# Modulation vectors: feature sums moved from TensorE to VectorE, weight loads spread over the dense blocks

## The chip, the cores and the metric

One core of one Trainium2 chip. The time is device microseconds of one execution, from the start to the end of the program; smaller is better. All arithmetic is float32. Products use a split: each operand is cut into a high part in a reduced float32 format and a low part (the rest), and three products of the parts replace one.

## The reference, cut to what matters

The program is two transformer blocks on 256 rows of 1024 features. The second block scales and shifts its rows with vectors that come from two condition vectors, `c` (for the latent rows) and `c_ctx` (for the context rows):

```python
def ada_params(cvec, w, b):            # w: 1024 x 9216
    m = jax.nn.silu(cvec) @ w + b
    return m.reshape(cvec.shape[0], N_ADA, 1, D_MODEL)   # N_ADA = 9 parts of 1024

def modulate(x, shift, scale):
    return x * (1 + scale) + shift
```

The first block (a delta-rule layer, a gated feed-forward, attention, a second gated feed-forward) doesn't use these nine parts. The second block uses parts 0 to 4 of both vectors and parts 5 to 8 of `c` alone.

## The kernel before, in words

Weights come from HBM in pieces of 1 MB into `raw`, a ring of three slots that one SyncE queue fills in the order of the list `LOADS`. A load waits until the piece three places earlier is released. For a weight piece ("cut") ScalarE makes the high part (`cut_hi`, L400) and VectorE the low part (`cut_lo`, L406); that subtraction releases the slot. Both parts have rings of three as well, so that the cut for step j + 3 is made behind step j of TensorE. Each engine's program is written out by hand, in a fixed order.

The order of the work is: the delta-rule layer (`g_qkv`, `g_z`; then the "unit" stage L1335 to L1418, the levels L1452 to L1523, first and second block), its output product `g_out`, a layer norm with turning (L675, L682), the feed-forward `up0` (22 steps) and `down0` (11 steps), a norm, `m_qkv` (12 steps), attention over 8 heads (L1936 to L1961), `m_out`, a norm, `up1`/`down1`, then the second block: `up2`/`down2` and `up3`/`down3` (context and latent rows), the mixing layer, `w_out`, `up4`/`down4`.

In an `up` step VectorE adds the low sums (L911, L913), multiplies (L916), makes the low part of the hidden rows (L905) and then the cut. ScalarE copies the sums (L879, L881), casts (L874), applies SiLU (L885) and then makes its half of the cut.

The modulation matrix is 36 pieces ("chunks") of 256 rows by 1024 columns, four to a part. They pass through the same ring, but uncut. TensorE multiplies them as plain float32: a stationary tile of 32 columns holds SiLU of the two vectors in columns 0 and 1 and zeros elsewhere, and four groups of 32 columns work side by side.

```python
    ADA_IN_FRONT = {("g_out", 3): range(0, 12), ("up0", 2): range(12, 15), ("m_qkv", 2): [15],
                    ("m_qkv", 3): [16], ("m_qkv", 5): [17], ("m_qkv", 7): [18], ("m_qkv", 9): [19],
                    ("m_out", 2): range(20, 28), ("up1", 2): range(28, 31), ("up1", 4): [31],
                    ("up4", 2): range(32, 36)}
```

The products of a chunk (`ada_chunk_pe`, L2102) stand: 0 to 4 in the unit stage, 5 to 7 between the levels, 8 to 11 in the second block, 12 to 14 around the turning behind `g_out`, 15 before that behind `down0`, 16 to 19 after steps 2, 4, 6 and 8 of `m_qkv`, 20 to 27 in attention, 28 to 30 around the turning behind `m_out`, 31 in `up1`, 32 to 35 around the turning behind `w_out`. When a part is complete, ScalarE copies its row out of PSUM (L2133), TensorE turns it into columns (L2113), and VectorE adds the bias (L2140).

Of the kernel before, what the change touches and what calls it, by code (L numbers as in the profile page):

```python
# [19 lines left out]
ALU = mybir.AluOpType  # L20
# [27 lines left out]
TAKES_OVER = {  # L48
    "ln_diag": ("exp_s", 1),
# [39 lines left out]
for _name, _width in [("ident", 128), ("ones", 128), ("level", 2 * 128), ("lev32", 5 * 32), ("id32", 32), ("uf", 128), ("ub", 128), ("causal", 384),  # L89
                      ("rope", 64), ("sel", 4 * 128), ("cd", 128), ("nsd", 128)]:  # L90
    _add_table(_name, _width)
# [3 lines left out]
def shape_tables():  # L95
# [24 lines left out]
    t["cd"], t["nsd"] = np.cos(th) / np.sqrt(P), -np.sin(th) / np.sqrt(P)  # L120
    table = np.zeros((P, N_TABLE), np.float32)
# [31 lines left out]
def build(nc, A, out):  # L153
# [168 lines left out]
    for c, (q, j) in enumerate(CUTS):  # L322
# [5 lines left out]
        if q.evicted:  # L328
# [10 lines left out]
            else:  # L339
# [5 lines left out]
    ADA_IN_FRONT = {("g_out", 3): range(0, 12), ("up0", 2): range(12, 15), ("m_qkv", 2): [15],  # L345
                    ("m_qkv", 3): [16], ("m_qkv", 5): [17], ("m_qkv", 7): [18], ("m_qkv", 9): [19],
                    ("m_out", 2): range(20, 28), ("up1", 2): range(28, 31), ("up1", 4): [31],
                    ("up4", 2): range(32, 36)}
# [32 lines left out]
    def load_stream(sp):  # L381
        sp.dma_start(x0[:, 1, :], A["x"][0, P:T, :]).then_inc(S("x_in1"), 16)
        for r, (q, j) in enumerate(LOADS):
            if r >= RING:
                last, i = LOADS[r - RING]
                if last is ada_w:
                    sp.wait_ge(*S("ada_used", i + 1))
# [14 lines left out]
    def cut_lo(dve, c):  # L402
        q, j = CUTS[c]
        r = place[q.name, j]
# [384 lines left out]
    def ln_sums_of_out(dve, n, q):  # L789
# [7 lines left out]
        if n == 0:  # L797
            ada_sum_dve(dve, 2)
# [37 lines left out]
    def ln_rows_load(act, n, g, b):  # L836
# [3 lines left out]
        else:  # L840
            act.wait_ge(*S("ada_cols", 3))
# [12 lines left out]
    UP1_ADA = {2: [("chunk", 31)], 4: [("cols", 7)]}  # L854
    UP4_ADA = {3: [("cols", 8)]}

    def ffn_pe(pe, n, gate=None, down_turn=None, turn=None, up_work={}):
        def up_more(j):
            ada_take_pe(pe, up_work.get(j, ()))
# [3 lines left out]
        def down_more(j):  # L863
            if down_turn and j == DOWN_AT:
                turn_pe(pe, down_turn, xn)
# [3 lines left out]
    def ffn_act(act, n, gate=None, up_work=None, down_work=None):  # L869
# [6 lines left out]
        def body(j, c, b):  # L876
# [10 lines left out]
            if gate is not None and j in GATE_AT:  # L887
                gate_rows_act(act, gate, GATE_AT.index(j))
            if up_work:
                up_work(act, j)  # L890
# [3 lines left out]
        def down(j, c, b):  # L894
            cut_ahead(act, c)
            if down_work and j == DOWN_AT:
# [3 lines left out]
    def ffn_dve(dve, n, up_work=None, down_work=None):  # L900
# [7 lines left out]
        def body(j, c, b):  # L908
# [10 lines left out]
            cut_ahead(dve, c)  # L919
            if up_work:  # L920
# [4 lines left out]
        def down(j, c, b):  # L925
            if n or j < KF // 2 - 2:
                cut_ahead(dve, c)
            if down_work and j == DOWN_AT:
# [159 lines left out]
    def gdn_in_act(act):  # L1088
# [10 lines left out]
        def body(j, c, b):  # L1099
# [9 lines left out]
            if j == 1:  # L1109
                gdn_gates_act(act)  # L1110
                silu_c_act(act, 0)
# [416 lines left out]
    def first_u_pe(pe, g):  # L1528
        b = (3, 7)[g]
        pe.wait_ge(*S("invtup", 4))  # L1530
        pe.wait_ge(*S("ada", 2))
# [139 lines left out]
    def gdn_pe(pe):  # L1671
        for n in range(4):
            group_pe(pe, n)
        for s in range(4):
            unit_pe(pe, 0, s, lambda: ada_chunk_pe(pe, s))
            unit_pe(pe, 1, s)
        unit_pe(pe, 0, 4, lambda: ada_chunk_pe(pe, 4))
# [7 lines left out]
        ada_cols_pe(pe, 0)  # L1685
# [4 lines left out]
        ada_chunk_pe(pe, 5)  # L1690
        for g in range(2):
            level_turn_pe(pe, 0, g)
        ada_chunk_pe(pe, 6)
        for g in range(2):
            level_w_pe(pe, 0, 6, g)
        ada_chunk_pe(pe, 7)
# [4 lines left out]
        ada_cols_pe(pe, 1)  # L1701
# [20 lines left out]
        ada_chunk_pe(pe, 8)  # L1722
        ada_chunk_pe(pe, 9)
        for g in range(2):
            second_o_pe(pe, g)
        ada_chunk_pe(pe, 10)
        ada_chunk_pe(pe, 11)
# [3 lines left out]
    def gdn_act(act):  # L1731
# [12 lines left out]
        ada_row_act(act, 0)  # L1744
# [8 lines left out]
        ada_row_act(act, 1)  # L1753
# [20 lines left out]
        ada_row_act(act, 2)  # L1774

    def gdn_dve(dve):
# [9 lines left out]
        ada_sum_dve(dve, 0)  # L1786
        for g in range(2):
            level_dve(dve, 0, 6, g)
        ada_sum_dve(dve, 1)
# [21 lines left out]
    def gdn_pool(pool):  # L1811
# [14 lines left out]
        pool.wait_ge(*S("v_ps", 2))  # L1826
        pool.memset(silu_c(3), 0.0).then_inc(S("silu_zero"), 1)
# [53 lines left out]
    def att_in_pe(pe):  # L1881
        def more(j):
            if j == 1:
                pe.wait_ge(*S("ada", 4))
            if j in (2, 4, 6, 8):
                ada_chunk_pe(pe, 15 + j // 2)
            if j == 10:
                ada_cols_pe(pe, 4)
# [4 lines left out]
    def att_in_act(act):  # L1893
        q = segs["m_qkv"]

        def body(j, c, b):
# [12 lines left out]
            if j == 9:  # L1909
                ada_row_act(act, 4)  # L1910
# [3 lines left out]
    def att_in_dve(dve):  # L1914
        q = segs["m_qkv"]

        def body(j, c, b):
# [4 lines left out]
            if j == 10:  # L1922
                ada_sum_dve(dve, 4)
# [4 lines left out]
    def att_pe(pe):  # L1928
# [1369 lines left out]
```

## Time and profile before

| | |
|---|---|
| time, three runs | 1692.78, 1692.72, 1686.62 us; median 1692.72 us |
| the profiled execution's own time | 1690.47 us |
| its span, first to last instruction | 1688.6 us |
| TensorE matmul busy | 1645.2 us, 97% of the span |
| VectorE busy | 1037.0 us, 61% |
| ScalarE busy | 837.4 us, 50% |
| mean granted TensorE clock | 0.993 |
| moved from HBM | 303.46 MB, 180 GB/s over the span |

Times below are microseconds from the start of the span. A row of the timeline gives start, duration, engine, line of the kernel, what is written and read, how many instructions are merged (two records for each plain float32 product), and in brackets how long the engine had been idle before and what ended that. The duration in the row is that of the first start to the last end. PE is TensorE's matmul, DVE VectorE, ACT ScalarE, POOL GpSimd.

### The profile page before, as it was taken

What the parts mean: (1) busy time and instruction counts of PE and PEld (TensorE: products, weight loads), DVE (VectorE), ACT (ScalarE), POOL (GpSimd) and SP (SyncE); (2) the same over time, 40 slices, a digit from 0 to 9 for tenths busy, and PEclk for the clock granted to TensorE, in tenths of its full rate; (3) what the DMA queues carried; (4) which work ended last, traced back from release to release, by engine and by line L of the source; (5) the groups of instructions that cost most, each with busy time, mean ns of one, the idle gap of its engine ahead of it and who ended that gap; (6) DMA issues with size and microseconds to landing.
All of it is one profiled execution on the core that took longest, in us unless ns stands there. A gap on an engine that the chain in (4) does not pass through costs nothing. (4 is left out here: it accounts for less than half of the span.)

```text
span 1688.6 us, 24861 instructions
## 1 busy us (share of the span) xinstructions
PE 1645.2 (97%) x10196; PEld 1419.4 (84%) x10196; DVE 1037.0 (61%) x1339; ACT 837.4 (50%) x1229; POOL 152.2 (9%) x163
## 2 busy tenths in 40 slices
PE   9998999999998999999999999999999999989998
PEld 8995878888776788888888888889889999968886
DVE  5856366664535676657775576658665464676653
ACT  5554435553336365533654465446555344445542
POOL 0232210000001100010001200012000020020000
PEclk9999999999999999999999999999999999999999
DMA  8552297755577777565765676554344142676652
GB/s 258 175 175 101 103 292 206 197 185 195 185 253 248 244 204 198 190 192 152 210 203 175 176 198 184 193 193 150 129 149 151 50 150 90 222 225 185 189 189 86
DMA packets 329160, 306.14 MB, mean 181 GB/s; under 512 B 11953, under 2 KB 286934, under 8 KB 328918
## 3 DMA queue, kind: packets, MB, share of 16 engines
q1 hardware_dynamic: 324390, 296.48, 56.5%
q10 hardware_dynamic: 4384, 7.01, 1.2%
q8 instruction: 81, 1.33, 0.3%
q0 software_dynamic: 272, 1.05, 0.2%
q14 instruction: 33, 0.27, 0.1%
HBM read 303.46 MB, written 1.05 MB: 180 GB/s over the span
## 5 line engine op out<-in xcount | busy, mean ns | idle before, releaser
L406 DVE TENSOR_TENSOR wlo<-raw,whi 128x2048 fp32r<-128x2048 f32 x246 | 565.4, 2300 | 370.8 <-ACT whi L400 370.6
L400 ACT CAST whi<-raw 128x2048 fp32r<-128x2048 f32 x246 | 467.2, 1901 | 253.4 <-PE ps L508 154.1
L450 PE MATMUL ps<-a_split,whi 128*128 128x512 f32 x1760 | 447.5, 394 | 4.0 <-DVE a_split L739 2.7
L450 PEld LDWEIGHTS ps<-a_split,whi 128*128 128x128 f32 x1760 | 316.6, 189 | 64.8 <-issue 8.4
L457 PEld LDWEIGHTS ps<-a_split,wlo 128*128 128x128 f32 x1760 | 240.7, 190 | 18.6 <-DVE wlo L406 0.9
L457 PE MATMUL ps<-a_split,wlo 128*128 128x256 f32 x1760 | 246.3, 282 | 0.4 <-DVE wlo L406 0.4
L442 PE MATMUL ps<-a_split,whi 128*128 128x256 f32 x1280 | 234.8, 286 | 0.0
L442 PEld LDWEIGHTS ps<-a_split,whi 128*128 128x128 f32 x1280 | 201.1, 193 | 0.8
L442 PE MATMUL ps<-a_split,wlo 128*128 128x256 f32 x640 | 181.7, 284 | 0.0
L508 PE MATMUL ps<-whi,fh 128*128 128x512 f32 x440 | 171.5, 390 | 0.0
L508 PE MATMUL ps<-whi,fl 128*128 128x512 f32 x440 | 171.3, 389 | 0.0
L508 PE MATMUL ps<-wlo,fh 128*128 128x512 f32 x440 | 171.2, 389 | 0.0
L527 PE MATMUL ps<-whi,a_split 128*128 128x512 f32 x512 | 163.5, 395 | 4.0 <-DVE wlo L406 3.1
L879 ACT COPY f_sig<-ps 128x256 f32<-128x256 f32 x110 | 40.8, 371 | 228.0 <-PE ps L450 216.2
L442 PEld LDWEIGHTS ps<-a_split,wlo 128*128 128x128 f32 x640 | 123.4, 193 | 0.0
L527 PEld LDWEIGHTS ps<-whi,a_split 128*128 128x128 f32 x512 | 96.1, 188 | 26.5 <-DVE wlo L406 4.5
L527 PE MATMUL ps<-wlo,a_split 128*128 128x512 f32 x256 | 99.8, 390 | 0.0
L508 PEld LDWEIGHTS ps<-whi,fl 128*128 128x128 f32 x440 | 82.6, 188 | 17.3
L508 PEld LDWEIGHTS ps<-wlo,fh 128*128 128x128 f32 x440 | 82.6, 188 | 17.0
L508 PEld LDWEIGHTS ps<-whi,fh 128*128 128x128 f32 x440 | 82.6, 188 | 16.9
L911 DVE TENSOR_TENSOR f_sig<-ps,f_sig 128x256 f32<-128x256 f32 x110 | 46.4, 422 | 52.4 <-ACT f_sig L879 52.4
L885 ACT ACTIVATE f_sig<-f_sig 128x256 f32<-128x256 f32 x110 | 46.0, 418 | 51.5 <-DVE f_sig L911 51.3
(398 smaller groups left out, 1732.7 us busy)
## 6 DMA issues: line engine op xcount, KB each, us to landing
raw<-in_f_w SPq DMA_DIRECT2D x132, 512.0 KB, 4.6
raw<-in_w_a SPq DMA_DIRECT2D x132, 512.0 KB, 4.4
raw<-in_w_ada SPq DMA_DIRECT2D x72, 512.0 KB, 4.2
raw<-in_w_in SPq DMA_DIRECT2D x68, 512.0 KB, 4.4
raw<-in_w_b SPq DMA_DIRECT2D x66, 512.0 KB, 4.4
raw<-in_a_w_in SPq DMA_DIRECT2D x32, 512.0 KB, 5.3
raw<-in_b_w_qkv SPq DMA_DIRECT2D x24, 512.0 KB, 6.1
raw<-in_a_w_out SPq DMA_DIRECT2D x8, 512.0 KB, 4.6
```

What stands on the lines that cost most here:

```text
L400: act.copy(whi[:, c % RING, :], raw[:, r % RING, :]).then_inc(S("hi_ready"), 1)
L406: dve.tensor_tensor(wlo[:, c % RING, :], raw[:, r % RING, :], whi[:, c % RING, :].bitcast(F32), ALU.subtract).then_inc(S("lo_ready"), 1)
L442: last = pe.matmul(out_ap, a, b, start=(i == 0), stop=(i == n - 1))
L450: return pe.matmul(o[:, :].rearrange("p (s t) -> p s t", s=2), wh[:, k, cols_], a_split[:, :, k, :], start=(k == 0), stop=(k == KD - 1))
L457: last = pe.matmul(o[:, 0:T], wl[:, k, cols_], ah[:, k, :], start=False, stop=False)
L508: last = pe.matmul(ps[4 + 2 * tt + h][:, :], x[:, k, cols_], y[:, kk, n], start=(k == 0 and i == 0), stop=(k == KF - 1 and i == 2))
L527: last = pe.matmul(ps[q.bank[first + tt]][:, :], x[:, 4 * half + kk, cols_], y[:, kk, :], start=(half == 0 and kk == 0 and i == 0), stop=( ...
L879: act.copy(f_sig[:, j % RING, :], ps[b[0]][:, T:2 * T]).then_inc(S("low_sums"), 1)
L885: act.activation(f_sig[:, j % RING, :], f_sig[:, j % RING, :], ACT.Silu).then_inc(S("silu"), 1)
L911: dve.tensor_tensor(sig, ps[b[0]][:, 0:T], sig, ALU.add).then_inc(S("gate_sum"), 1)
```

## The change

Each chunk is now summed on VectorE. Chunk by chunk and row block by row block (two in a chunk), VectorE adds the block times SiLU of the vector's value (one per partition) into an accumulator of 128 x 1024. For parts 0 to 4 that is done for both vectors, for parts 5 to 8 for `c` alone. When a part is complete, TensorE sums the accumulator over the partitions: a stationary tile of 32 columns with ones in one column, four column groups, 8 products for a part of both vectors and 4 for a part of one. The copy, the turn and the bias stay as they were. The work on a chunk stands in VectorE's queue directly in front of the low part of the cut that follows the chunk in the load order.

The chunks are loaded in other places: eight in `up0`, four in `down0`, five in `m_qkv`, three in `m_out`, seven in `up1`, one in `down1`, seven in `up2`, one in `down2`. The accumulators of parts 0 to 4 lie in `x1`, so the load of the context rows into `x1` moves behind the sum of part 4. The zeroing of the stationary tiles on GpSimd and two of the three SiLU calls go. Three of the scales and gates of the second block are made in step 5 of `up3`, and the last gate moves there from `up4`.

```diff
-    ADA_IN_FRONT = {("g_out", 3): range(0, 12), ("up0", 2): range(12, 15), ("m_qkv", 2): [15],
...
+    ADA_IN_FRONT = {}
+    for first, where_ in ((0, [("up0", j) for j in (4, 6, 8, 10, 14, 16, 18, 20)]), (8, [("down0", j) for j in (2, 4, 6, 8)]),
+                          (12, [("m_qkv", j) for j in (1, 3, 5, 7, 11)] + [("m_out", j) for j in range(3)]),
+                          (20, [("up1", j) for j in range(9, KF, 2)] + [("down1", 1)]),
+                          (28, [("up2", j) for j in range(9, KF, 2)] + [("down2", 1)])):
...
     def cut_lo(dve, c):
         q, j = CUTS[c]
+        for i in ADA_IN_FRONT.get((q.name, j), ()):
+            ada_dve(dve, i)
...
+    def ada_dve(dve, j):
+        w, dst, kk = ada_begin(dve, j), ada_to(j // 4), j % 4
         for h in range(2):
+            for v in ada_vecs(j // 4):
+                c, count = silu_c[:, v, bass.ds(2 * kk + h, 1)], ("ada_used", "ada_used1")[v]
+                if kk == h == 0:
+                    op = dve.tensor_scalar(dst[:, v, :], w[:, h, :], c, None, ALU.mult)
+                else:
+                    dve.wait_ge(*S(count, 2 * j + h))
+                    op = dve.scalar_tensor_tensor(dst[:, v, :], w[:, h, :], c, dst[:, v, :], ALU.mult, ALU.add)
+                op.then_inc(S(count), 1)
+
+    def ada_rows_pe(pe, part):
+
+        pe.wait_ge(*S("ada_used", 8 * part + 8))
+        if part < 5:
+            pe.wait_ge(*S("ada_used1", ada_steps(4 * part + 3)))
...
+        vecs = ada_vecs(part)
+        for v in vecs:
             for i in range(4):
...
+                last = pe.matmul(ada_bank(part)[32 * i:32 * i + 32, 0:256], tab("col32", 2)[:, v, :],
+                                 ada_to(part)[:, v, 256 * i:256 * i + 256], start=(v == 0), stop=(v == vecs[-1]))
+        last.then_inc(S("ada_ps"), 1)
...
+    UP_ADA = [{10: [("rows", 0)], 12: [("cols", 0)], 20: [("rows", 1)]},
+              {4: [("cols", 4)], 17: [("rows", 5)], 19: [("cols", 5)]},
+              {2: [("rows", 6)], 4: [("cols", 6)], 17: [("rows", 7)], 19: [("cols", 7)]},
+              {2: [("rows", 8)], 4: [("cols", 8)]}, {}]
+    DOWN_ADA = [{1: [("cols", 1)], 8: [("rows", 2)], 10: [("cols", 2)]}, {}, {}, {}, {}]
...
-        ada_chunk_pe(pe, 28)
-        ada_chunk_pe(pe, 29)
+        ada_rows_pe(pe, 4)
         turn_ln_pe(pe, 3)
-        ada_chunk_pe(pe, 30)
```

The sum over partitions of part 3 stands after step 7 of `m_qkv`, its turn after step 10. The other calls of `ada_chunk_pe` are taken out without anything in their place.

## Rows read from the trace of the kernel before

**Rows 1.** The profile page, busy time by engine: engine, busy us, share, instructions.
```profile
PE 1645.2 (97%) x10196; PEld 1419.4 (84%) x10196; DVE 1037.0 (61%) x1339; ACT 837.4 (50%) x1229; POOL 152.2 (9%) x163
```

**Rows 2.** Timeline, TensorE, unit stage: start, us, engine, line, tiles, count, idle before.
```profile
149.40 0.44 PE L1413 MATMUL ps<-table,unit_p 128*128 128x128 f32 x2
...
151.50 0.65 PE L1382 MATMUL ps<-unit_w,unit_t 128*32 128x128 f32 x16
...
152.51 0.44 PE L1413 MATMUL ps<-table,unit_p 128*128 128x128 f32 x2
...
154.59 0.65 PE L1382 MATMUL ps<-unit_w,unit_t 128*32 128x128 f32 x16 [1.22 <-DVE unit_t L1418]
```

**Rows 3.** Timeline, TensorE, the levels and the second block.
```profile
184.64 2.05 PE L1487 MATMUL ps<-invt,x 128*128 128x128 f32 x16
...
208.45 1.93 PE L2102 MATMUL ps<-raw,gb 128*32 128x256 f32 x32
```

**Rows 4.** Timeline, TensorE, from the last product of g_out.
```profile
238.99 1.93 PE L2102 MATMUL ps<-raw,silu_b 128*32 128x256 f32 x32
240.85 1.99 PE L675 MATMUL ps<-cols,table 128*128 128x512 f32 x4
```

**Rows 5.** Timeline, VectorE, the norm rows behind g_out.
```profile
241.03 2.70 DVE L816 SCALAR_TENSOR_TENSOR xn<-x,small,gb 128x512 f32<-128x512 f32 x4
```

**Rows 6.** Timeline, TensorE, attention, head 2 to head 3.
```profile
529.89 1.07 PE L2102 MATMUL ps<-raw,silu_b 128*32 128x256 f32 x16
...
532.23 0.55 PE L1946 MATMUL ps<-table,a_s 128*128 128x128 f32 x3 [0.41 <-DVE a_s L2040]
```

**Rows 7.** Groups by line, VectorE: mean ns of one behind busy us.
```profile
L822 DVE SCALAR_TENSOR_TENSOR x<-xn,small,gb 128x512 f32<-128x512 f32 x16 | 11.0, 744 | 0.0
...
L2344 DVE TENSOR_SCALAR xn<-x,small 128x1024 f32<-128x1024 f32 x10 | 7.5, 752 | 9.0 <-POOL small L2339 7.4 <-POOL small L2280 1.6
```

**Rows 8.** Timeline, VectorE, up0: a late step, then a full steady one.
```profile
261.75 0.42 DVE L911 TENSOR_TENSOR f_sig<-ps,f_sig 128x256 f32<-128x256 f32 x1
...
266.66 0.42 DVE L911 TENSOR_TENSOR f_sig<-ps,f_sig 128x256 f32<-128x256 f32 x1
...
288.89 0.42 DVE L911 TENSOR_TENSOR f_sig<-ps,f_sig 128x256 f32<-128x256 f32 x1 [0.58 <-ACT f_sig L879]
...
290.21 0.42 DVE L905 TENSOR_TENSOR fl<-f_act,fh 128x256 fp32r<-128x256 f32 x1
291.60 2.29 DVE L406 TENSOR_TENSOR wlo<-raw,whi 128x2048 fp32r<-128x2048 f32 x1 [0.97 <-ACT whi L400]
294.48 0.42 DVE L911 TENSOR_TENSOR f_sig<-ps,f_sig 128x256 f32<-128x256 f32 x1 [0.59 <-ACT f_sig L879]
```

**Rows 9.** Timeline, ScalarE, up0: the copy that follows a step of TensorE.
```profile
294.07 0.37 ACT L879 COPY f_sig<-ps 128x256 f32<-128x256 f32 x1 [2.51 <-PE ps L450]
```

**Rows 10.** Timeline, VectorE, m_qkv and the start of attention.
```profile
441.58 2.28 DVE L406 TENSOR_TENSOR wlo<-raw,whi 128x2048 fp32r<-128x2048 f32 x1
...
520.42 0.56 DVE L2021 SCALAR_TENSOR_TENSOR a_s<-ps,table 128x384 f32<-128x384 f32 x1 [2.64 <-PE ps L1937]
```

**Rows 11.** Timeline, TensorE, m_qkv: the fourth step, and a piece two steps on.
```profile
459.39 0.50 PE L527 MATMUL ps<-whi,a_split 128*128 128x512 f32 x1 [1.48 <-DVE wlo L406]
...
470.53 1.07 PE L2102 MATMUL ps<-raw,silu_b 128*32 128x256 f32 x16
```

**Rows 12.** Timeline, TensorE, w_out to up4.
```profile
1489.42 3.57 PE L704 MATMUL ps<-table,xn 128*128 128x128 f32 x16 [3.72 <-DVE xn L2344]
...
1497.53 1.15 PE L450 MATMUL ps<-a_split,whi 128*128 128x512 f32 x4 [2.68 <-DVE a_split L739]
```

**Rows 13.** Windows: us, busy by engine, granted clock (PEclk), DMA share, GB/s.
```profile
141.00:146.00 5.00, 4.41 (x36) 1.98 (x36) 1.54 (x3) 0.75 (x2) 1.95 (x3) 0.50 0.17 35
249.00:371.00 122.00, 122.00 (x700) 107.19 (x697) 83.82 (x110) 66.21 (x105) 0.00 (x0) 1.00 0.69 200
440.00:519.00 79.00, 75.25 (x391) 59.20 (x390) 37.92 (x33) 29.98 (x32) 0.00 (x0) 1.00 0.68 241
```

More of the change, by code:

```diff
@@ L343, in build, with ada_steps, ada_vecs @@
             last_in[b] = (q, j)
-    ADA_IN_FRONT = {("g_out", 3): range(0, 12), ("up0", 2): range(12, 15), ("m_qkv", 2): [15],
-                    ("m_qkv", 3): [16], ("m_qkv", 5): [17], ("m_qkv", 7): [18], ("m_qkv", 9): [19],
-                    ("m_out", 2): range(20, 28), ("up1", 2): range(28, 31), ("up1", 4): [31],
-                    ("up4", 2): range(32, 36)}
+    ADA_IN_FRONT = {}
[3 more added lines that the diff above has]
+                          (28, [("up2", j) for j in range(9, KF, 2)] + [("down2", 1)])):
+        for i, at_ in enumerate(where_):
+            ADA_IN_FRONT[at_] = [first + i]
+    assert sorted(sum(ADA_IN_FRONT.values(), [])) == list(range(36))
+    def ada_steps(j):
+        return 2 * (j + 1)
+    def ada_vecs(part):
+        return (0, 1) if part < 5 else (0,)
     LOADS = []
@@ L2057, in lo_part, with ada_to @@
            .then_inc(S("o_lo"), 1)
[L2060 to L2061 removed]
+    ADA_BANK = (3, 3, 3, 7, 3, 3, 3, 3, 3)
     row_b2 = at("row_b2", 58, [P, 2, 256])
[L2064 to L2066 removed]
+    ada_acc = [at(f"ada_acc{i}", (60, 47)[i], [P, 1, D]) for i in range(2)]
+    silu_c = sm(2 * KD).rearrange("p (w k) -> p w k", w=2)
     def ada_row(part):
[L2069 to L2070 removed]
+        return row_b2[:, part % 2, :]
+    def ada_to(part):
+        return x1f.rearrange("p (w n) -> p w n", w=2) if part < 5 else ada_acc[(part - 5) % 2]
     ada = adat[:, :].rearrange("p (f w) -> p f w", w=2)
@@ L2101, in ada_chunk_pe @@
+    def ada_rows_pe(pe, part):
+        pe.wait_ge(*S("ada_used", 8 * part + 8))
+        if part < 5:
+            pe.wait_ge(*S("ada_used1", ada_steps(4 * part + 3)))
+        if part != 3:
+            wait_from(pe, *S("ada", min(part, 3) if part < 5 else part))
+        if part == 4:
+            pe.wait_ge(*evicted("m_qkv", 11))
+        if part == 7:
+            pe.wait_ge(*S("gate_row", 2))
+        vecs = ada_vecs(part)
+        for v in vecs:
             for i in range(4):
-                last = pe.matmul(ada_bank(part)[32 * i:32 * i + 32, 0:256], silu_c(part)[:, 2 * kk + h, :],
-                                 w[:, h, 256 * i:256 * i + 256], start=(kk == 0 and h == 0),
-                                 stop=(kk == 3 and h == 1))
@@ L2118, in ada_take_pe, with silu_c_act @@
         for kind, i in todo:
-            if kind == "chunk":
-                ada_chunk_pe(pe, i)
+            if kind == "rows":
+                ada_rows_pe(pe, i)
             else:
                 ada_cols_pe(pe, i)
-    def silu_c_act(act, n):
+    def silu_c_act(act):
         act.wait_ge(*S("cols_ready", 4))
-        act.wait_ge(*S("silu_zero", n + 1))
-        for w, name in enumerate(("c", "c_ctx")):
-            act.activation(silu_c(3 * n)[:, :, w], col(name, 0, 8), ACT.Silu).then_inc(S("silu_c"), 1)
+        for v, name in enumerate(("c", "c_ctx")):
+            act.activation(silu_c[:, v, :], col(name, 0, 8), ACT.Silu).then_inc(S("silu_c"), 1)
     def ada_row_act(act, part):
-        act.wait_ge(*S("ada_used", 4 * part + 4))
+        act.wait_ge(*S("ada_ps", part + 1))
         wait_from(act, *S("ada_cols", part - 1))
@@ L2193, in gate_rows_pe @@
     def gate_rows_pe(pe, n, h):
+        if h == 0 and n < 2:
+            pe.wait_ge(*S("ada", (7, 9)[n]))
         pe.wait_ge(*S("gate_diag", 2 * n + h + 1))
```

185 lines of the change are left out of this document (70 added, 115 removed).

## The prediction

> **What bounds the kernel now.** I read the page first: TensorE is busy for 97% of the span [rows 1]. So a change pays only where it shortens what TensorE does or waits for, and costs wherever it makes TensorE wait. Then I read TensorE's timeline at every place where a chunk stands, to see whether it filled a wait; then VectorE's timeline in `up0` and `m_qkv`, where the work goes; last the windows, for the clock and the loads.
>
> VectorE's 61% misleads: in `up0` its queue is in step with TensorE and the spare time comes as two short waits in each step. Change and no change differ here by about 0.5%, 8.5 us, as far as this kernel can be measured.
>
> **What goes from TensorE.** Two chunks take 1.93 [rows 3], less the tail of the last record 0.93 each; all 36 are 33 us. Most of it is cover:
>
> - Unit stage, chunks 1 to 4. With a chunk between, L1382 starts 2.10 behind L1413; in the other unit, without one, 2.08, and 1.22 of that is a wait for VectorE [rows 2]. The chunk fills the wait: gain 0. Chunk 0 runs at half the clock [rows 13], some 1.9 long, and ScalarE's and VectorE's evictions cover about 0.5: gain 1.4.
> - Levels, 5 to 7: the products run without a wait up to 184.64 [rows 3]; evictions end about when the product before does. Gain 2.9, and 0.4 for two turns of columns. Of 8 and 9 an eviction of some 0.6 shows through: gain 1.3. 10 and 11 stand in the norm chain: 0. Together **-6.0**.
> - Behind `g_out`, 12 and 13 delay L675 to 240.85 [rows 4], but L682 behind it needs the first scaled row, which VectorE starts at 241.03 [rows 5]. L675 takes about 1.8, so without chunks L682 starts at 241.75 and not 242.7: 0.9, and 0.45 for chunk 14. **-1.4**; behind `m_out` the same, **-1.35**.
> - Attention, 20 to 27: the next transpose waits 0.41 for VectorE though a chunk stands before it [rows 6]. The loop is scores, row maximum, probabilities, transpose; no chunk is in it. Only the last shows: **-0.6** with VectorE's small sum.
> - 31, in a dense place: **-1.0**. 32 to 35, before L704 and L450, which wait 3.72 and 2.68 anyway [rows 12]: 0.
>
> **What comes to VectorE.** The operation is not in the trace at this width. Nearest is L822, 128x512, two tiles and a scalar: 744 ns [rows 7]; four of its kind in a row take 2.70 [rows 5], so start to start 0.65. The cut of 2048 elements takes 2.29 and the sum of 256 takes 0.42 [rows 8], 1.04 ns per element; 512 more cost 0.53. I take **1.19** start to start. A tensor times a scalar at 1024 takes 0.752 [rows 7], some 0.68 start to start; it opens each part. A chunk for two vectors is 4 x 1.19 = 4.8 (the first of a part 3.75); for one vector the sums hang on each other, 2 x 1.31 = 2.6. In all 136 us. Bounds per operation: 0.68, if the sum ran at the rate of L2344, and 1.31, if each waited out the last.
>
> **up0, the step that decides.** A step of TensorE is 294.48 - 288.89 = 5.59 [rows 8]; it ended at about 294.0 [rows 9]. VectorE's chain is L911 at 288.89, L905 at 290.21, a wait of 0.97 for ScalarE's cast, the cut at 291.60, a wait of 0.59. Where it was late it went at 266.66 - 261.75 = 4.91 [rows 8]. With a chunk: 1.67 to the end of L905, 4.78, 2.21 for the cut, 8.66 (the 0.97 is covered). A pair of steps takes 13.57 against TensorE's 11.17: 2.4 behind per pair. The margin: the cut ends at 293.89, the step that reads it starts at about 288.4 + 11.2 = 299.6 and needs the low part 1.6 later: 7.3, but only 3.5 behind the first chunk since VectorE starts late.
>
> Walking the queue: chunks 0 and 1 cost nothing, 2 costs 1.1, 3 costs 2.5; the steps without a chunk and the cheap opening of part 1 make good for chunk 4; 5, 6 and 7 cost 2.3, 2.5, 2.4. **+10.8**, in which TensorE's sum and turn of part 0 are hidden. Behind VectorE's queue nothing but the cut waits, and behind the cut TensorE. The third step of `down0` is 0.9 late, **+0.9**; the other `down` steps leave room (5.5 against 2.3 + 4.8/2).
>
> **m_qkv.** Chunk 12 stands before the cut at 441.58 [rows 10]. That cut then ends at 441.6 + 3.75 + 2.3 = 447.6. Counting back from 459.39 over the wait of 1.48 [rows 11], a chunk and three steps of 5.5 (two and a start-up lie between 459.39 and 470.53), the step before ends at 445.5: TensorE waits 2.1. The fourth step waits about 1.1 for its load, since the slot was released later. In the last three steps chunks 16 to 18 bring 13.3 to VectorE; it had 2.64 idle before the first score [rows 10] and more before; I find it 1.1 behind TensorE at the first score, half of which is there now. Against this, four chunks (3.7), the waits of before (79.0 - 75.25 = 3.75 [rows 13]) and 0.3 for chunk 15 go, and the sum of part 3 (1.0) comes. 7.8 - 1.0 - 3.2 - 0.6: **-3.0**.
>
> **The rest on TensorE.** Sums over partitions, 8 products as in a chunk: parts 1 and 2, +2.0; part 4 hides in the norm; parts 5 to 8 with four products, +2.0. Turns of columns in new dense places, +0.9. `up1` and `up2`: one-vector chunks make a pair 11.5 against 11.17, 0.3 behind; seven pairs use 2.3 of the margin: 0. Their loads: below.
>
> **The clock behind w_out.** L704 waited 3.72 and then 16 products took 3.57, where sixteen of that size take 2.05 at full clock [rows 3]: the lower of the two levels, 1.2 GHz [rows 12]. Now TensorE waits about 4.5 before `up4`, since chunks 34 and 35 are gone. I take the same price there, **+1.7**; below, 0.
>
> **Sum:** -6.0 - 1.4 - 1.35 - 0.6 - 1.0 - 3.0 + 10.8 + 0.9 + 4.0 + 0.9 + 1.7 = **+5.0**. On the profiled execution's 1690.5 that is 1695.5; it lies 2.2 under the median of the runs, on which it would be 1697.7. I say **1697**.
>
> **Rivals.**
>
> *The hidden chunks were not hidden.* If the loops around 1 to 4, 10, 11, 20 to 27 and 32 to 35 close up when TensorE is freer, 18 x 0.93 = 16.7 come back: 1680. For it: TensorE's 97%. Against: four waits that stand right behind a chunk [rows 2, 6, 12]. 0.13.
>
> *VectorE keeps pace.* It decides at 3.6 us a chunk, 0.9 an operation; then 11.7 fall away: 1685. At 1.31 an operation, up0 costs 14.5 instead: 1701. Only the row of L2344 speaks for the fast side, and it reads one tile. 0.12.
>
> *The clock falls in the unit stage* (the slower side). Of a half period of 3.1, TensorE works 3.1 - 1.22 = 1.9 [rows 2]. At the lower level its streaming doubles and its start-ups don't; I take half of 1.9, 1.0, and over nine half periods 9: 1706. It decides when the waits of 1.22, now in both units, are enough for the lower level. For it: at the stage's start, where TensorE had stood still for a while, the window shows 0.50 [rows 13]. Against: with a wait of 1.22 in every second half period the clock held. The Trainium skill, TensorE: Matmul & The Clock Gate, section HAM oscillation — how this bites in real kernels, says that a loop of short bursts and waits can drop to the low clock again in every round. By that rule the sum would be +14 and not +5, and chunks that only fill waits are worth keeping. The trace shows such a fall behind the long waits alone. 0.10.
>
> *Loads come late in up1 and up2.* There a pair of steps now has three loads. At the rate of `up0`, 200 GB/s at a share of 0.69 [rows 13], three take 3 x 1.05 / 0.29 = 10.9 of 11.17. It fits, with nothing left; if a pair slipped by 1 us beyond the margin, 14 pairs cost up to 14: 1711. 0.08.
>
> My forecast has 0.57: 1688 to 1704.
>
> **Chances and range.** Within the forecast: same 0.38, slower 0.12 (the VectorE operation towards 1.31, gains before `up0` missing), faster 0.07. Slower: 0.12 + 0.10 + 0.08 = 0.30. Faster: 0.07 + 0.11 of the first rival + 0.05 of the second = 0.23. Same: 0.38 + 0.02 + 0.07 = 0.47. The range, 1684 to 1708, takes in the second and third rivals and leaves out the first and the fourth.
>
> **What would show it.** In `up0`, four records per chunk of about 1.28 and TensorE waiting for `wlo` some five times by 1 to 2.5, a stage of 134 where it was 122. One wait of 2 at the second step of `m_qkv`. The unit stage as long as before at clock 1.00. Attention as long as before. A low clock at the start of `up4`. The prediction is wrong if `up0` is under 126 or over 140, if attention or the unit stage shortens, or if the clock falls there.

## The result and the profile after

The changed kernel takes 1707.5 us (median of four runs, 1704.1 to 1709.9), the kernel before 1690.9 beside it (1686.6 to 1692.8): ratio 1.0102, 95% interval 1.0087 to 1.0117. It is 1.0% slower. The forecast was 1697 us and no measurable change; its range, 1684 to 1708, just held the time.

TensorE is busy for 16 us less than before and the span is 16 us longer. The page, busy time by engine, against [rows 1]:

```profile
PE 1629.5 (96%) x9732; PEld 1414.4 (83%) x9732; DVE 1159.3 (68%) x1451; ACT 840.8 (49%) x1225; POOL 154.4 (9%) x160
```

So some 32 us more of the span are time in which TensorE does nothing. I cut both traces into stages at the first product of each (lengths in us; in brackets the time at the lower clock, where there was any):

| stage | before | after | difference |
|---|---|---|---|
| unit stage | 30.2 (6.2) | 27.9 (3.4) | -2.3 |
| levels, second block | 45.0 | 40.4 | -4.6 |
| g_out and its norm | 32.3 | 33.8 (3.4) | +1.5 |
| up0 | 123.0 | 135.3 (3.4) | +12.3 |
| down0 and its norm | 68.2 | 69.9 | +1.7 |
| m_qkv | 79.2 | 75.8 | -3.4 |
| attention | 29.4 | 32.4 (8.9) | +3.0 |
| m_out and its norm | 32.3 | 33.2 (4.7) | +0.9 |
| up1 | 124.5 | 124.6 | +0.1 |
| up2 | 126.1 | 132.8 (6.8) | +6.7 |
| up3 | 125.6 | 126.6 | +1.0 |
| mixing layer | 319.2 (10.2) | 316.1 (3.4) | -3.1 |
| up4 | 124.9 | 127.5 (6.2) | +2.6 |

In the mixing layer the two kernels do the same. Its length follows the clock in every kernel run here: about 316.1 us with 3.4 at the lower clock, 317.8 with 6.8, 319.2 with 10.2 and 320.9 with 13.7. So some 3 us of a whole time are chance, in the changed kernel's favour in these two profiles, and a stage says more than the whole.

**VectorE in up0.** The timeline of the changed kernel, a step with a chunk and the next one, which answers to [rows 8]:

```profile
269.00 0.42 DVE L942 TENSOR_TENSOR f_sig<-ps,f_sig 128x256 f32<-128x256 f32 x1
...
270.65 4.86 DVE L2099 SCALAR_TENSOR_TENSOR x<-raw,small,x 128x1024 f32<-128x1024 f32 x4
275.44 2.28 DVE L426 TENSOR_TENSOR wlo<-raw,whi 128x2048 fp32r<-128x2048 f32 x1
277.64 0.41 DVE L942 TENSOR_TENSOR f_sig<-ps,f_sig 128x256 f32<-128x256 f32 x1
...
280.34 2.29 DVE L426 TENSOR_TENSOR wlo<-raw,whi 128x2048 fp32r<-128x2048 f32 x1 [0.97 <-ACT whi L418]
282.55 0.42 DVE L942 TENSOR_TENSOR f_sig<-ps,f_sig 128x256 f32<-128x256 f32 x1
```

L942 to L942 is 277.64 - 269.00 = 8.64 with a chunk and 282.55 - 277.64 = 4.91 without: 13.55 for a pair of steps, for which TensorE needs 11.17. Four sums take 4.86 in a row, 1.19 to 1.20 from start to start, though the profile page's group (the stages up to attention together) gives one of them 1291 ns:

```profile
L2099 DVE SCALAR_TENSOR_TENSOR x<-raw,small,x 128x1024 f32<-128x1024 f32 x70 | 86.3, 1291 | 1.3 <-DMA raw<-in_w_ada 1.3
```

TensorE's timeline shows what follows from it: waits for the low part of the cut. It also shows the new sum over the partitions, which nothing hides. Below it is the line of TensorE's list of waits (total, times, longest); all four lie in up0:

```profile
304.92 1.50 PE L477 MATMUL ps<-a_split,wlo 128*128 128x256 f32 x8 [2.15 <-DVE wlo L426]
...
310.65 1.07 PE L2116 MATMUL ps<-x,table 128*32 128x256 f32 x16
...
367.91 1.22 PE L477 MATMUL ps<-a_split,wlo 128*128 128x256 f32 x8 [2.12 <-DVE wlo L426]
```
```profile
PE ps L477 <- DVE wlo L426: 7.1, 4, 2.2
```

**up2.** Here TensorE, ScalarE and VectorE each have to be read, in this order:

```profile
799.62 1.53 PE L470 MATMUL ps<-a_split,whi 128*128 128x512 f32 x6
...
808.50 0.69 PE L2126 MATMUL ps<-table,row_b 128*128 128x128 f32 x2 [3.37 <-ACT row_b L2145]
808.84 3.33 PE L470 MATMUL ps<-a_split,whi 128*128 128x512 f32 x7
```
```profile
805.97 0.42 ACT L912 ACTIVATE f_sig<-f_sig 128x256 f32<-128x256 f32 x1 [3.18 <-DVE f_sig L942]
806.29 1.88 ACT L418 CAST whi<-raw 128x2048 fp32r<-128x2048 f32 x1
808.08 0.37 ACT L2145 COPY row_b<-ps 128x256 f32<-128x256 f32 x1
```
```profile
804.19 1.41 DVE L834 SCALAR_TENSOR_TENSOR xn<-x,small,gb 128x512 f32<-128x512 f32 x2
805.52 0.42 DVE L942 TENSOR_TENSOR f_sig<-ps,f_sig 128x256 f32<-128x256 f32 x1
```

TensorE wants to turn part 6's row and waits 3.37 for ScalarE's copy of it. The copy takes 0.37; it stands behind the SiLU, which had waited 3.18 for VectorE's sum L942, which stood behind two norm instructions. The row's data had been ready since the sums over partitions at 793. The granted clock fell at 807.4, within the wait, and the first products behind it run at the lower level: seven records of L470 take 3.33, where six took 1.53 a step earlier.

**Attention.** TensorE, first heads, against [rows 6]:

```profile
531.11 0.90 PE L1963 MATMUL ps<-table,a_s 128*128 128x128 f32 x3 [3.32 <-DVE a_s L2045]
...
535.56 0.55 PE L1963 MATMUL ps<-table,a_s 128*128 128x128 f32 x3 [1.04 <-DVE a_s L2045]
...
539.04 0.55 PE L1963 MATMUL ps<-table,a_s 128*128 128x128 f32 x3 [1.43 <-DVE a_s L2045]
```

From head to head it is 3.48, as before: without a chunk the wait is 1.0 longer, and the loop no shorter. What is new is the clock. Windows of the changed kernel over the unit stage, levels, up0, attention, m_out, up2 and up4 (columns as in [rows 13]; the sixth figure of a row is the granted clock):

```profile
141.60:169.50 27.90, 18.38 (x312) 12.10 (x311) 18.51 (x44) 15.71 (x45) 8.91 (x11) 0.94 0.01 2
169.50:209.90 40.40, 36.43 (x323) 34.78 (x323) 16.15 (x26) 18.12 (x34) 12.33 (x14) 1.00 0.01 1
243.50:378.80 135.30, 128.22 (x739) 110.14 (x740) 116.17 (x141) 65.96 (x107) 0.00 (x0) 0.99 0.76 226
524.50:556.90 32.40, 19.79 (x104) 15.47 (x105) 21.84 (x61) 18.69 (x58) 5.56 (x7) 0.86 0.19 66
556.90:582.10 25.20, 25.20 (x114) 19.97 (x113) 15.48 (x14) 7.56 (x6) 3.83 (x4) 0.91 0.65 173
776.60:909.40 132.80, 129.44 (x730) 111.66 (x729) 110.14 (x142) 71.73 (x114) 6.87 (x10) 0.97 0.79 234
1510.70:1638.20 127.50, 126.97 (x705) 110.75 (x706) 82.37 (x107) 69.10 (x109) 4.17 (x2) 0.97 0.60 174
```

Before, all of these but the unit stage stood at 1.00.

### The profile page after: what moved, and what is told of

It is laid out like the page before. It is cut to its first block, busy times and chain, and to the rows that moved or that the text cites. A ratio compares the mean times of both kernels' runs of the same rounds, so it can differ in the third digit from the quotient of the medians.

```text
span 1705.0 us, 24088 instructions
## 1 busy us (share of the span) xinstructions
PE 1629.5 (96%) x9732; PEld 1414.4 (83%) x9732; DVE 1159.3 (68%) x1451; ACT 840.8 (49%) x1225; POOL 154.4 (9%) x160
## 4 chain that ended last, share of the span: by engine, by line
PE 73%; DVE 15%; ACT 6%; issue 3%; DMA 2%; POOL 1%; ACTq 0%; SPq 0%; DVEq 0%; POOLq 0%
PE ps L528 17%; PE ps L462 16%; PE ps L470 15%; PE ps L477 8%; PE ps L547 7%; DVE wlo L426 5%; ACT whi L418 4%; DVE x L2099 3%; PE ps L2721 1%; DMA raw<-in_f_w 1%; PE ps L2620 1%; DVE f_sig L942 1%; PE ps L567 1%; PE ps L702 1%; DVE ada_acc L2099 1%
## 5 line engine op out<-in xcount | busy, mean ns | idle before, releaser
L470 PE MATMUL ps<-a_split,whi 128*128 128x512 f32 x1760 | 454.6, 398 | 6.4 <-DVE a_split L759 5.6
L470 PEld LDWEIGHTS ps<-a_split,whi 128*128 128x128 f32 x1760 | 320.1, 191 | 68.9 <-issue 12.5
L462 PE MATMUL ps<-a_split,wlo 128*128 128x256 f32 x640 | 181.7, 284 | 0.0
L2099 DVE SCALAR_TENSOR_TENSOR x<-raw,small,x 128x1024 f32<-128x1024 f32 x70 | 86.3, 1291 | 1.3 <-DMA raw<-in_w_ada 1.3
```

Of the source, the lines that this page charges most:

```text
L462: last = pe.matmul(out_ap, a, b, start=(i == 0), stop=(i == n - 1))
L470: return pe.matmul(o[:, :].rearrange("p (s t) -> p s t", s=2), wh[:, k, cols_], a_split[:, :, k, :], start=(k == 0), stop=(k == KD - 1))
L2099: op = dve.scalar_tensor_tensor(dst[:, v, :], w[:, h, :], c, dst[:, v, :], ALU.mult, ALU.add)
```

## The experiments

Ratios are to the kernel before, run beside it on the same chip, with 95% intervals. The changed kernel has 1.0102.

**1. narrow: VectorE's sums with nearly no width.** In the changed kernel:

```diff
-    op = dve.scalar_tensor_tensor(dst[:, v, :], w[:, h, :], c, dst[:, v, :], ...)
+    op = dve.scalar_tensor_tensor(dst[:, v, 0:8], w[:, h, 0:8], c, dst[:, v, 0:8], ...)
```

> The changed kernel, but in every chunk VectorE's sums after the first of a part are 8 columns wide and not 1024, so that most of the sum over features is left out; number and order of instructions, waits, loads and TensorE's work stay. Theory L (the loss is VectorE's queue, which makes TensorE wait for the cuts in up0 and delays the first score of attention): the stage up0 falls from 135.3 to about 125, the start of attention comes 1 to 2 earlier, the whole is 12 to 14 us shorter, about 1694. Theory C (the loss is TensorE at the lower clock, since the chunks no longer fill its waits): up0 shortens by 2 at most, the low stretches at 210, 551, 807 and 1500 stay, the whole is at 1704 or above. If L holds for up0 alone, 1694 is still above the kernel before (1690.9), and the rest belongs to C and to a wait in up2.

Measured: 1690.6 us, ratio 1.0006 (0.9991 to 1.0021). up0 takes 125.6 instead of 135.3, m_qkv 71.7 instead of 75.8, attention 30.8 instead of 32.4, m_out 23.0 instead of 25.2. Attention still has 10.2 us at the lower clock (before it had none), and up2 still takes 131.7, with the same wait of 3.37 for the row copy. The width of VectorE's sums costs the change 1.0%, and 9.7 us of that in up0. It isn't all: TensorE is rid of its products and VectorE of its sums, and the kernel is still no faster than before.

**2. onevec: only the second vector's sums narrow, and only in up0.**

```diff
-    op = dve.scalar_tensor_tensor(dst[:, v, :], w[:, h, :], c, dst[:, v, :], ...)
+    n = 8 if v and j < 8 else D
+    op = dve.scalar_tensor_tensor(dst[:, v, 0:n], w[:, h, 0:n], c, dst[:, v, 0:n], ...)
```

> The changed kernel with the second vector's sums of chunks 0 to 7 (the first up) 8 columns wide, so that the second vector of the first two parts is wrong and two of a chunk's four instructions take next to nothing; the places, the loads and all waits are as in the change. If up0's +12.3 us is the work of VectorE in a chunk's step, that step falls from 8.64 to about 6.4 us, a pair of steps to about 11.3 against TensorE's 11.2, and up0 comes out at 126 to 128 us, the whole at 1697 to 1700 us. Rival: the loads or the partition sums cost, then up0 stays above 130 us.

Measured: 1697.9 us, ratio 1.0048 (1.0033 to 1.0064); up0 125.6, the same as with all sums narrow. The four instructions of a chunk take 2.75 here:

```profile
267.99 0.42 DVE L942 TENSOR_TENSOR f_sig<-ps,f_sig 128x256 f32<-128x256 f32 x1
...
269.64 2.75 DVE L2100 SCALAR_TENSOR_TENSOR x<-raw,small,x 128x1024 f32<-128x1024 f32 x4
...
274.51 0.41 DVE L942 TENSOR_TENSOR f_sig<-ps,f_sig 128x256 f32<-128x256 f32 x1
```

The step is 6.52, the pair about 11.4, 0.2 over TensorE's 11.17, which the margin carries. So one vector's sums are free in up0 and the second's are the whole 9.7. The other 2.6 us of up0's +12.3 are not VectorE's width: two sums over partitions of 1.07, a turn of 0.38 and a wait of 0.60 at the first product make 3.1, an account from the rows of the timeline that no run tests by itself.

**3. pool: the second vector's sums on GpSimd.** For chunks 0 to 7, with a free accumulator as scratch:

```diff
+    pool.tensor_scalar(ada_acc[0][:, 0, :], w[:, h, :], c, None, ALU.mult)
+    pool.tensor_tensor(dst[:, 1, :], dst[:, 1, :], ada_acc[0][:, 0, :], ALU.add)
...
-    for v in ada_vecs(j // 4):
+    for v in ada_vecs(j // 4) if j >= 8 else (0,):
```

> The changed kernel with the second vector's sums of the first two parts (chunks 0 to 7, in the first up) done by GpSimd, as a product and an addition of 128x1024 each; VectorE keeps the first vector's. If up0 is longer because VectorE has four sums in a chunk's step (8.64 us against TensorE's 11.2 for two steps, with 4.90 for the other one), a chunk's step falls to about 6.2 us, two steps to 11.1, and up0 comes out at 126 to 129 us (135.3 in the changed kernel), the whole at 1699 to 1702 us. Rival: GpSimd and VectorE slow each other when both work on whole rows, so that VectorE's instructions get longer while GpSimd's run; then up0 stays at 132 us or more and the whole above 1704. Second rival: where the chunks stand and how they load is what costs, not the sums: up0 stays at 135.

Measured: 1751.8 us, ratio 1.0364 (1.0340 to 1.0387), up0 181.7 us. Groups by line in that stage, VectorE and then GpSimd:

```profile
L2112 DVE SCALAR_TENSOR_TENSOR x<-raw,small,x 128x1024 f32<-128x1024 f32 x14 | 25.2, 1797 | 18.5 <-DMA raw<-in_w_ada 18.3
L947 DVE TENSOR_TENSOR f_act<-f_act,f_sig 128x256 f32<-128x256 f32 x20 | 15.8, 790 | 4.5 <-ACT f_sig L912 4.5
L942 DVE TENSOR_TENSOR f_sig<-ps,f_sig 128x256 f32<-128x256 f32 x21 | 8.7, 415 | 2.1 <-ACT f_sig L906 2.1
```
```profile
L2098 POOL TENSOR_SCALAR ada_acc<-raw,small 128x1024 f32<-128x1024 f32 x13 | 58.9, 4533 | 45.5 <-DMA raw<-in_w_ada 44.9
L2100 POOL TENSOR_TENSOR x<-x,ada_acc 128x1024 f32<-128x1024 f32 x13 | 43.2, 3322 | 1.1
```

The rival holds, and more than it said. VectorE's sum goes from 1277 ns (its mean in up0 of the changed kernel) to 1797, L947 from 425 to 790; L942, which reads one operand from PSUM, stays at 415. And GpSimd takes 4.5 + 3.3 us for a row block, 15.7 for a chunk, where a pair of steps has 11.17, so the ring's slots come free late; 41 us of the stage were at the lower clock besides. The Trainium skill, GPSIMD Engine Reference, section Key points, says that GpSimd shares its ways into SBUF with VectorE and collides with instructions that read two SBUF operands or run in a two-port mode; the three VectorE rows agree, 1797 and 790 against an undisturbed 415. This run says nothing against VectorE as the cause in up0, but the idle GpSimd is no way out.

**4. late: part 6's columns two steps later in up2.**

```diff
-    {2: [("rows", 6)], 4: [("cols", 6)], 17: [("rows", 7)], 19: [("cols", 7)]},
+    {2: [("rows", 6)], 6: [("cols", 6)], 17: [("rows", 7)], 19: [("cols", 7)]},
```

and VectorE's addition behind it at step 7.

> The changed kernel, with the turn of part 6's row in up2 behind step 6 and not step 4, and VectorE's addition of the bias in step 7 and not 5. Nothing is left out. Theory W (in up2 TensorE stands 3.37 us before that turn, because ScalarE's copy of the row stands behind VectorE's norm rows in the first four steps, and then runs at the lower clock for 6.8 us): up2 falls from 132.8 to about 127, the whole by 6, about 1701. Rival: the copy holds up TensorE wherever it stands, or VectorE's lag takes the place of the wait: the wait only moves, the whole changes by under 2 us.

Measured: 1707.5 us, ratio 1.0098 (1.0069 to 1.0128); up2 130.3 instead of 132.8, none of it at the lower clock. The wait of 3.37 and the fall with it are gone, and 4.2 us of loss remain, with a wait of 1.01 for the row copy at part 7's columns. The whole is no shorter, against the expected 6 us. In this execution the mixing layer was 4.7 longer, with 13.7 us at the lower clock, so the whole can't show the 2.5 that up2 gained.

**5. latest: part 7's columns later too** (step 21, its addition in down2).

> The changed kernel with the columns of part 6 at step 6 of up2 and those of part 7 at its step 21, two steps later each, their additions behind them. If what up2 lost is the wait for the row copy that ScalarE has behind its other work (3.4 us at one of the two places, 1.0 to 3.2 at the other) and the clock behind it, both waits go, and up2 falls from 132.8 us to 127.5 to 129 (126.1 before; two partition sums of 0.64 and two turns of 0.4 us remain). Rival: it is VectorE's sums in steps 9 to 21 that set the pace there; then up2 stays at 130 us or more with no wait on the row copy left.

Measured: 1705.6 us, ratio 1.0092 (1.0075 to 1.0109). up2 takes 129.0, and these are all the waits of TensorE in it:

```profile
832.35 1.21 PE L477 MATMUL ps<-a_split,wlo 128*128 128x256 f32 x8 [1.18 <-DVE wlo L426]
...
837.35 1.13 PE L2216 MATMUL ps<-g_diag,table 128*128 128x512 f32 x2 [0.77 <-DVE adat L2152]
```

Of +6.7 us in up2, 3.8 were the two waits for the copy with the clock behind them. Of the other 2.9, about 1.3 are two sums over partitions, 0.4 is the turn still in up2, and 1.0 is that these two waits are 1.95 where before had two of 0.96 together.

**6. warm: TensorE work without a use where the chunks had been.** Products of the chunks' shape, their result unused, in the second block, at the start and in heads 1 to 5 and 7 of attention, and before and behind the turning of up4:

```diff
+    def fill_pe(pe, n=1):            # 8 n products of 128 x 32 by 128 x 256
+        for _ in range(2 * n):
+            for i in range(4):
+                pe.matmul(ps[3][32 * i:32 * i + 32, 0:256], tab("col32", 2)[:, 0, :], table[:, 0:256], ...)
```

> The changed kernel with extra TensorE work of the shape of a chunk (8 products, result unused) where chunks 10, 11, 20 to 28 and 32 to 35 used to stand: two in the second block, two and six in attention, four around the turning behind w_out. Theory C (removed fillers cost clock): the low stretches at 210.1, 551.4 and the ones at 1500 and 1510 shrink or go, the second block to g_out, the end of attention and up4 are 1 to 3 us shorter each, the whole by 6 to 8, about 1700. Rival (TensorE's work was on the path, the added 14 x 0.93 = 13 us cost what they take): the whole rises by 5 to 13, 1712 to 1720. If the clock doesn't matter and the work is hidden: 1707.

Measured: 1703.7 us, ratio 1.0081 (1.0059 to 1.0102). More work on TensorE, and the kernel is faster than without it. Attention takes 30.2 us (32.4), m_out 23.0 (25.2), g_out 22.5 (24.2), up4 124.7 (127.5), all without a stretch at the lower clock. The window from attention's start on, against the changed kernel's 0.86:

```profile
522.60:555.00 32.40, 26.54 (x242) 17.65 (x242) 22.81 (x62) 20.39 (x60) 6.30 (x8) 1.00 0.19 67
```

The four stages give back 8.9 us and the whole 3.8. The mixing layer was 4.8 longer, with 13.7 us at the lower clock. up1 was 2.5 longer at full clock, by one wait for the copy of part 5's row. This copy stood on ScalarE behind a cast that waited for its load; ScalarE, then TensorE:

```profile
696.96 1.90 ACT L418 CAST whi<-raw 128x2048 fp32r<-128x2048 f32 x1 [1.70 <-DMA raw<-in_f_w]
698.77 0.36 ACT L2157 COPY row_b<-ps 128x256 f32<-128x256 f32 x1
```
```profile
699.19 0.44 PE L2138 MATMUL ps<-table,row_b 128*128 128x128 f32 x2 [2.67 <-ACT row_b L2157]
```

**7. cold: the other way round.** The kernel before, with the products of chunks 20 to 27 cut to a fraction:

```diff
+    few = 20 <= j < 28
-    for h in range(2):
-        for i in range(4):
+    for h in range(1 if few else 2):
+        for i in range(4) if kk == 0 or not few else [3]:
+            n = 8 if few and kk else 256
...
```

> The kernel before with the products of chunks 20 to 27 (in attention) cut to a tenth or so, which makes the second vector and most of parts 5 and 6 wrong; VectorE's and ScalarE's work is as before. If the missing products alone let the clock fall, attention and the projection behind it lose 1 to 3 us (53.5 us before, 57.6 in the changed kernel, 55.7 where nearly all products were cut) with some 4 to 9 us at the low clock, and the whole is 1 to 2 us longer, though TensorE has 7 us less to do. Rival: products in attention cost their own time, the whole is 1 us or more shorter.

Measured: 1690.8 us, ratio 0.9997 (0.9984 to 1.0010). Attention and m_out, windows:

```profile
517.70:549.60 31.90, 22.90 (x134) 17.46 (x135) 16.32 (x57) 18.88 (x59) 4.92 (x7) 0.81 0.74 263
549.60:574.50 24.90, 24.90 (x132) 19.68 (x131) 14.65 (x14) 8.16 (x8) 3.10 (x4) 0.96 0.61 187
```

Together 56.8 us instead of 53.5, with less work and nothing of the change in it. The wait before the first transpose is 2.71 here and 3.32 in the changed kernel. So the missing products alone make attention 2.5 longer. In the changed kernel that is 2.2 of the +3.0, since warm takes as much away. The 0.8 that stays in warm goes with VectorE: TensorE waits 0.82 for it in the scores of attention in both, and not with the sums narrow. The whole isn't longer, against the expected 1 to 2 us. In this execution m_qkv was 1.0 shorter, which I can't explain, the mixing layer 1.5 (6.8 us at the lower clock and not 10.2) and the unit stage 0.5.

**8. both: late and warm together.**

> The changed kernel with the two earlier edits together: the columns of part 6 two steps later, and TensorE work without a use in the gaps that the old products had filled. If the two losses are separate, their stage gains add: up2 at 130.3 us, attention at 30.2, the projection behind it at 23.0, up4 at 124.7, and the whole at 1698 to 1703 us. Rival: the clock only falls somewhere else instead (as in the mixing layer of the run with the filler alone), and the whole stays at 1704 or more.

Measured: 1703.9 us, ratio 1.0084 (1.0065 to 1.0104), no better than warm alone, and 1 us above what was expected. Attention is at 30.2, m_out at 23.0, up4 at 124.7, but up2 takes 134.0: the wait of 3.37 is gone at part 6's columns, and one of 3.23 is there at part 7's, where it had been 1.01 in experiment 4. In up1 the copy of part 5's row costs 2.55 again. At both places the cast in front of the copy had waited for its load (1.58 in up1, 1.37 in up2). The clock also fell in the norm behind g_out (12.2 us instead of 9.7). The gains of 4 and 6 don't add: the wait for the copy comes back at another place.

**9. three: narrow, late and warm together.**

> The changed kernel with all three edits: VectorE's sums 8 columns wide (so the modulation is wrong in nearly all columns and their time is nearly gone), the columns of part 6 later, the filler on TensorE. If VectorE's time, the wait for the row copy and the clock behind missing products are all that the change lost, this has the gains of the change alone: 1683 to 1687 us, up0 at 125.6, attention with its projection at 53 us. Rival: something else in the new order costs (loads, the partition sums): 1688 us or more.

Measured: 1683.0 us, ratio 0.9959 (0.9944 to 0.9975); up0 125.6, attention with m_out 52.4. Without VectorE's width and with the cover put back, the rearranged kernel is 0.4% faster than before. Little more was to be gained in this arrangement; up2 (130.4) is the one long stage still well above before, by 4.3 us.

**10. free: the same question put to the kernel before.** The products of every chunk but a part's first are cut to one of 8 columns, that first to four; loads, waits and order stay.

```diff
-    for h in range(2):
-        for i in range(4):
+    for i in range(4) if kk == 0 else [3]:
+        n = 256 if kk == 0 else 8
...
```

> The kernel before, with the chunk's products cut down: four products for the first chunk of a part and one of 8 columns for every other, so that most of the sum is left out; loads, waits and everything on the other engines stay. It shows what TensorE's chunk work was worth by itself. My account (half of it filled waits): the unit stage and levels give 6 to 7, m_qkv 3 to 4, up1 1, and the lower clock behind w_out takes 2 back: 8 to 11 shorter, about 1681. Rival H (all of it was on the path, TensorE being 97% busy): 36 x 0.93 = 33, less what is kept 3: about 1661. Rival C in full (the fillers kept the clock up everywhere): 0 to 4 shorter.

Measured: 1684.8 us, ratio 0.9967 (0.9952 to 0.9982). The chunks' products are busy for 11.3 us and not 38.2, and the kernel gains 5.6 us. Attention and m_out get longer in it too (55.7 us against 53.5, 10.2 of them at the lower clock).

**11. spread: one part of the change alone.** In the kernel before, the products stay on TensorE. Only chunks 15 to 19 leave m_qkv:

```diff
-    ("m_qkv", 2): [15], ("m_qkv", 3): [16], ("m_qkv", 5): [17], ("m_qkv", 7): [18], ("m_qkv", 9): [19],
+    ("up0", 6): [15], ("down0", 2): [16], ("down0", 4): [17], ("down0", 6): [18], ("down0", 8): [19],
```

> The kernel before with one part of the change alone: chunks 15 to 19 are not loaded in front of m_qkv's steps but in front of up0's step 6 and down0's steps 2, 4, 6 and 8, and their products stay on TensorE and go with them. If five products of 1.07 us and a wait for a transfer of 3.7 us are what m_qkv loses, m_qkv falls from 79.2 to 72 to 74 us, up0 and down0 grow by 1.5 and 5 us, the norm before m_qkv falls by 1, and the whole is 1 to 3 us shorter than before (ratio 0.998 to 0.9995). Rival: down0's loads can't take another 4 MB, the wait moves there with its products: down0 grows by 8 us or more and the whole is not shorter.

Measured: 1687.1 us, ratio 0.9984 (0.9972 to 0.9995). m_qkv falls from 79.2 to 69.9, more than expected; up0 grows by 1.4, down0 by 6.5 and the norm behind it by 0.6 (it was to fall by 1), with two waits like this one behind a chunk in down0:

```profile
397.94 0.50 PE L508 MATMUL ps<-whi,fh 128*128 128x512 f32 x1 [1.04 <-DVE wlo L406]
```

**12. allup: the same, all five chunks in up0** (16 to 19 in front of steps 12, 14, 16 and 18).

> As the run that moved chunks 15 to 19 with their products on TensorE out of m_qkv (1687.1 us), but all five into up0 (steps 4, 10, 12, 14 and 16), none into down0, where TensorE had waited twice for VectorE's cut (1.04 and 1.12 us). If those waits come from the chunks' transfers delaying down0's weights, they don't come back in up0, whose steps are longer: up0 grows from 123.0 to 128 to 129.5 us (five products of 1.07 us, two turns of 0.38), down0 stays at 61.0, m_qkv at 69.9, and the whole is 1685 to 1686.5 us, ratio about 0.997. Rival: up0's loads are as tight, its two steps get waits of a microsecond at the chunks, and the whole is 1687 us or more.

Measured: 1684.1 us, ratio 0.9970 (0.9958 to 0.9982). Windows over up0, down0 and m_qkv:

```profile
248.50:378.10 129.60, 129.51 (x793) 110.73 (x789) 84.63 (x111) 67.24 (x107) 0.00 (x0) 1.00 0.79 230
378.10:438.00 59.90, 59.90 (x266) 49.59 (x265) 28.57 (x23) 22.47 (x16) 0.70 (x2) 1.00 0.58 193
446.00:515.90 69.90, 69.24 (x323) 57.44 (x321) 37.86 (x31) 30.50 (x32) 0.00 (x0) 1.00 0.60 197
```

TensorE is busy in all but 0.8 us of the three. up0 pays 6.6 for five chunks and two turns; m_qkv gives 9.3 back, 5.8 of TensorE's work and 3.5 of the 4.2 in which it had waited. This version beats both kernels, and it has VectorE's sums nowhere. But its gain is not all from the move. The stages that it touches give 2.9 us (with 0.8 lost in the norm behind down0), 0.2%. In the profiled executions another 3.1 come from the mixing layer, which had 3.4 us at the lower clock and not 10.2. In spread the touched stages give 0.7 of the measured 2.7.

## Why the prediction was wrong

**What held.** The sizes in VectorE's queue did: 1.19 from start to start (measured 1.19 to 1.20), a chunk's step of 8.66 (8.64), a late step of 4.91 (4.91). So did one sum that hangs on the one before, 1.31 from start to start (1.31). So did the second step of m_qkv: a wait of 1.86 where I had 2.1, and the stage at -3.4 for -3.0. The unit stage and the levels gave 6.9 for 6.0. None of the four rivals came. The cover was cover (free and cold), and VectorE doesn't keep pace. In the unit stage, where the wait of 1.22 now comes seven times, the lower clock of the stage's start lasted 3.4 us, up to 10.2 in other runs of the change, and did not return there. The loads cost TensorE nothing in up1 (+0.1), but that is closer than it looks: ScalarE's casts waited for them seven times there, 7.5 us together, where before none did, and in warm and both one such wait held up the row copy.

**The step that failed first is "Attention: -0.6" together with "The clock behind w_out ... below, 0".** I saw that the chunks in attention fill waits and took "fills a wait" to mean "costs and gives nothing". I priced the clock at one place, up4, +1.7 (measured +2.6). It fell at five: g_out, up0, attention with m_out, up2 and up4. For attention and m_out I had -0.6 and, with the norm, -1.35; they came out at +3.9. Warm and cold show from both sides that the missing products bring the lower clock. In all eight profiled runs without products there, attention and m_out had 3.4 to 13.7 us of it, and in none of the six with products or filler. What it costs depends on where it falls: the two stages took 53.3 to 57.7 us together without, 52.4 to 53.5 with. Narrow had 10.2 us of it and 53.7.

**The second is "Turns of columns in new dense places, +0.9".** I priced the turn as TensorE's own 0.4 and didn't ask who copies the row, and behind what in ScalarE's queue. In up2 that copy is behind a SiLU that waits for VectorE, which has the norm rows of the first steps. In up2 it cost 3.8 us with the clock, of +6.7 (late and latest), and in warm and both another 2.5 in up1.

**The third is a term that I took for hidden:** "TensorE's sum and turn of part 0 are hidden" in up0's lateness. With VectorE's sums out of the way (onevec, narrow) up0 was still 2.6 longer than before; I had 1.0, for part 1. In up0 as a whole this made little: +12.3 against +11.8, the two errors against each other. VectorE's part was 9.7 for my 10.8, but made otherwise: four waits of 7.1 together where I had walked through to five of 10.8, and then 3.4 us at half the clock, about 1.7. The 0.9 between is not assigned.

**The gains in the norms, -1.4 and -1.35, did not come:** g_out with its norm +1.5, m_out's norm alone -0.2. Behind g_out VectorE's rows set the end: TensorE waits 1.53 for them at 237.39. With the filler the two stages take 31.9, 0.4 less than before. How much of the +1.5 is the clock in g_out and how much the later rows isn't settled, since in experiments 8 and 9 the clock fell in the norm instead.

By terms: attention and m_out 4.7 worse than forecast, the norms 4.0, up2 some 5, up0 with its sums 0.5, up4 0.9; the delta-rule layer 0.9 better, m_qkv 0.4, and the mixing layer 3.1 by chance. That makes about 11, the distance from +5.0 to the measured +16.4 of the profiled span. That the range still held the time was luck in part: it was drawn for VectorE's price and the clock in the unit stage, and neither made the difference.

**On the clock rule cited in the prediction.** In attention the trace bears part of it out. The lower clock (1.2 of 2.4 GHz) came twice in a loop of short bursts, 530.9 to 534.3 and 551.4 to 561.6 in the changed kernel, not in each head. The Trainium skill, TensorE: Matmul & The Clock Gate, section HAM oscillation — how this bites in real kernels, describes a matmul loop that waits 3 to 5 us for DMA in every round, and there it returns in every one. In the unit stage, with bursts of 1.9 and waits of 1.22, it didn't return at all. I had weighed the rule in the unit stage, where nothing of it came, and not in attention, where TensorE was left with 19.8 busy of 32.4.

## What to carry to other kernels

Before you take work off the bounding engine, ask of each piece whether it fills a wait. If it does, taking it away gains nothing and may cost the clock: run a copy with that work nearly removed first. Here that copy (free) says 0.3%. Price a moved step by the queue of every engine that touches it, the 0.37 us copy on ScalarE too. And take a rearrangement apart: one part of this one (where five chunks stand) was worth 0.2% by its own stages and 0.3% as measured, and the rest hid it.

## What the runs showed of the hardware

- VectorE and GpSimd slow each other on whole rows in SBUF: 128x1024 sums 1277 to 1797 ns, 128x256 products 425 to 790, while VectorE's additions with an operand in PSUM stayed at 415. GpSimd took 4.5 us (mean) for a 128x1024 product with a scalar beside VectorE's work in up0, and 2.85 for the first one, before it.
- VectorE's 128x1024 fused product and sum lasts 1.28 to 1.29 us, and four of them start 1.19 to 1.20 apart when each depends on the one two before it, 1.31 when each depends on the one before. Two such instructions whose width is cut to 8 columns still left 2.75 for the four.
- A wait of TensorE does not tell by its length alone what the clock will do. Behind 2.15 us at 304.92 the clock fell (305.6 to 309.1), behind 2.12 at 367.91 in the same stage it didn't. Seven waits of 1.22 were harmless; those of 2.6 and more at 207.92, 531.11, 808.50 and 1503.04 were each followed by a stretch at half the clock, or stood in one. That is no rule either: 2.68 at 1497.53 before and 2.67 at 699.19 in warm passed without a fall.
